# Joining three edits in a Mamba-2 / conformer decoder block: output part, passage to the conformer, and the tail of the scan

### What does this kernel compute?

```python
h = layer_norm(x)                                    # DEPTH is 1
proj = h @ w_in                                      # xs, z, B, C, dt, glu, cgate
y_ssd = rms_norm(ssd(...) * silu(z))                 # 1024 channels, 2 groups of 512
u = glu_a * sigmoid(glu_b)                           # conformer: GLU
v = causal_depthwise_conv(u, w, width 31)            # 1024 channels
y_conf = silu(layer_norm(v)) * silu(cgate)
mix = concat(y_ssd, y_conf) @ w_out + b_out
x1 = layer_norm(alpha * h + mix)                     # affine G1, B1
x2 = layer_norm(alpha * x1 + sigmoid(x1 @ w_gate) * (p @ w_ple))   # affine G2, B2
```

### Which lines change?

1. **Tail of `phase_ssd`.** The taps, `bga` and `bgb` are loaded by POOL in its step s = 5 of `phase_ssd`, ahead of the first output chunks, and the identity `d32x` is built there, both as bf16. For chunks 30 and 31 the gate multiply and the root's chain are on DVE, the scaling of chunk 30 on ACT and that of 31 on DVE.
2. **Passage and gate halves.** All 32 blocks of `W31` are bf16 products 128x1024 on DVE, four per GLU unit, behind one block `W0` of 128x2048; POOL makes none. Inside a bank the four token phases are now the fastest index, so `conv_ev` reads PSUM with a stride of four elements. Sigmoid and multiplication become one SiLU on ACT: `silu_g` from PSUM to `gy`, `silu_n` on all 1024 columns; `gate_m` and `sil` are gone.
3. **`phase_out`.** `g0` is on POOL, `t0` runs a step earlier in ACT's program. `r2a` writes its product back into the bank, `r2b` reads it there, `tm` is gone, and the next projection into that bank waits for `r2b` (`rb`) and no longer for `r2a` (`ra`). `hT_ev` of the first chunk stands ahead of the statistics of the second. The affine of chunk 14 and the last one of chunk 15 are on DVE.

```diff
+            if s == 5:
+
+                e.dma_start(out=g.taps[:, :, :], in_=g.c31s_d[:, :, :]).then_inc(g.tap_ld, 16)
+                for t_, d_ in ((g.bga, g.bga_d), (g.bgb, g.bgb_d)):
+                    e.dma_start(out=t_[:, :], in_=d_[:, :]).then_inc(g.tap_ld, 16)
...
+                e.tensor_copy(out=g.d32x[:, :, :], in_=d32.unsqueeze(2).to_broadcast([128, 32, 4])).then_inc(g.d32_ok, 1)
...
+                    if cs[1] == 31:
+                        continue
...
+        for c in (30, 31):
+            mi = c - 16
+            e.wait_ge(yt_ok, 2 * (mi + 1))
+            e.wait_ge(gz_ok, 2 * (mi + 1))
...
+        newton_stt(e, tkd, rve, y, rtb, 4).then_inc(rms_ok, 1)
+        for gg in range(2):
+            ins = e.tensor_scalar_mul(out=yn[1][:, gg * 512:(gg + 1) * 512], in0=yt[1][:, gg * 512:(gg + 1) * 512],
+                                      scalar1=y[:, 2 + gg:3 + gg])
+        ins.then_inc(yn_last, 1)
...
+            ins = e.activation(out=yn[0][:, gg * 512:(gg + 1) * 512], in_=yt[0][:, gg * 512:(gg + 1) * 512], func=AF.Copy,
+                               scale=rms[1][:, gg:gg + 1])
+        ins.then_inc(yn_ok, 1)
...
-    def w31_part(e, blk, sem):
-        h = blk // 16
-        src = cvo[:, 2 * h, 0:544].rearrange("p (a b) -> p a b", a=16)[:, blk % 16, :]
-        e.tensor_tensor(out=W31[:, blk, :, :], in0=d32[:, :].unsqueeze(1).to_broadcast([128, 34, 32]),
-                        in1=src.unsqueeze(2).to_broadcast([128, 34, 32]), op=ALU.mult).then_inc(sem, 1)
+    def w31_part(e, blk):
+
+        e.tensor_tensor(out=W31[:, blk, :, :, :],
+                        in0=g.taps[:, blk, 4:36].rearrange("p (j s) -> p j s", s=4).unsqueeze(2).to_broadcast([128, 8, 32, 4]),
+                        in1=g.d32x[:, :, :].unsqueeze(1).to_broadcast([128, 8, 32, 4]), op=ALU.mult).then_inc(w31_d, 1)
...
-                            in0=g.PS[4 + G % 2][:, :].rearrange("p (b s c) -> p b s c", b=4, s=4),
+                            in0=g.PS[4 + G % 2][:, :].rearrange("p (b c s) -> p b s c", b=4, s=4),
...
-        def gate_m(n, h):
-            e.wait_ge(sgg_ok, 2 * n + h + 1)
-            if n >= 2 and h == 0:
-                e.wait_ge(yT, n - 1)
-            e.tensor_tensor(out=gy[n % 2][:, h * 512:(h + 1) * 512], in0=g.PS[6][:, :], in1=sgg[:, :], op=ALU.mult).then_inc(g_ok, 1)
...
-            e.tensor_tensor(out=nn[n % 2][:, sl], in0=nn[n % 2][:, sl], in1=sgn[:, :], op=ALU.mult).then_inc(ns_ok, 1)
...
+        e.wait_ge(g.d32_ok, 1)
+        e.wait_ge(g.tap_ld, 48)
+        e.tensor_tensor(out=W0[:, :, :, :], in0=g.taps[:, :, 2:4].unsqueeze(2).to_broadcast([128, 32, 32, 2]),
+                        in1=g.d32x[:, :, 0:2].unsqueeze(1).to_broadcast([128, 32, 32, 2]), op=ALU.mult).then_inc(w31_d, 1)
         for i in range(8):
-            for blk in range(5 * i // 2, 5 * (i + 1) // 2):
-                w31_part(e, blk, w31_d)
+            for blk in range(4 * i, 4 * i + 4):
+                w31_part(e, blk)
...
-                gate_m(n, 0)
                 if q < 3:
                     glu(q + 1, 4 + i)
-                gate_m(n, 1)
-                sil(n, 0)
                 if i < 3:
                     gam(n + 1)
-                sil(n, 1)
 
...
+        def silu_g(n, h):
...
+            e.activation(out=gy[n % 2][:, h * 512:(h + 1) * 512], in_=g.PS[6][:, :], func=AF.Silu).then_inc(g_ok, 1)
...
+        def silu_n(n):
             e.wait_ge(nb_ok, n + 1)
-            if 2 * n + h >= 1:
...
-                sig_g(n, 0)
-                sig_n(n, 0)
-                sig_g(n, 1)
+                silu_g(n, 0)
+                silu_n(n)
+                silu_g(n, 1)
                 if i < 3:
                     norm(n + 1)
...
+        for m in range(4):
+            g0(m)
+        e.wait_ge(const_ld, 64)
+            if t < NP - 2:
+                g0(2 * t + 4)
+                g0(2 * t + 5)
...
-            if m > 0:
-                e.wait_ge(rb, 2 * (m - 1) + nb + 1)
-            e.tensor_tensor(out=tm[nb][:, :], in0=g.PS[6 + nb][:, :], in1=sg[nb][:, :], op=ALU.mult).then_inc(ra, 1)
+            e.tensor_tensor(out=g.PS[6 + nb][:, :], in0=g.PS[6 + nb][:, :], in1=sg[nb][:, :], op=ALU.mult).then_inc(ra, 1)
 
...
-                    e.wait_ge(b1_ok, m + 1)
-                e.scalar_tensor_tensor(out=h1[m % 6][:, sl], in0=h1[m % 6][:, sl], scalar=ALPHA, in1=tm[nb][:, :], op0=ALU.mult,
+                e.scalar_tensor_tensor(out=h1[m % 6][:, sl], in0=h1[m % 6][:, sl], scalar=ALPHA, in1=g.PS[6 + nb][:, :], op0=ALU.mult,
                                        op1=ALU.add).then_inc(rb, 1)
             e.wait_ge(rb, 2 * m + 2)
...
-                stats1(a)
             if t >= 1:
                 hT_ev(p)
             if t < NP:
+                stats1(a)
                 r_add(b, 0)
...
-            if t < NP - 1:
-                g0(a + 2)
-                g0(b + 2)
             if t >= 1:
...
+            if t == NP - 1:
+                e.wait_ge(const_ld, 64)
+                affine(a, n1_ok, a + 1, G1, B1, g1_d, b1_d)
+        affine(NCH - 1, o_ok, NCH, G2, B2, og_d, ob_d)
...
-                e.wait_ge(ra, 2 * (m - 1) + nb + 1)
+                e.wait_ge(rb, 2 * (m - 1) + nb + 1)
```

More of the change, by code:

```diff
@@ L1047, in yn_T @@
             mi = c - 16
-            e.wait_ge(yn_ok, mi + 1)
+            if c < 31:
+                e.wait_ge(yn_ok, mi + 1)
+            else:
+                e.wait_ge(yn_last, 1)
             e.wait_ge(xdt_ok, min(mi + 3 - mi % 2 + 1, 16))
@@ L1613, in phase_out @@
     sg = [sb(nc, st, f"sgC{j}", [128, 512], F32) for j in range(2)]
-    tm = [sb(nc, st, f"tmC{j}", [128, 512], F32) for j in range(2)]
     bst = [sb(nc, st, f"bstC{j}", [128, 2, 6], F32) for j in range(2)]
@@ L1769, in r2b, with affine @@
             stats(h1[m % 6], l2, m)
+        def affine(m, count, first, a, b, sem_a, sem_b):
+            x = h1[m % 6]
+            e.wait_ge(count, first)
+            e.tensor_tensor(out=x[:, :], in0=x[:, :], in1=a[:, :], op=ALU.mult).then_inc(sem_a, 1)
+            e.wait_ge(sem_a, 1)
+            e.tensor_tensor(out=x[:, :], in0=x[:, :], in1=b[:, :], op=ALU.add).then_inc(sem_b, 1)
         e.wait_ge(row_ld, 48)
@@ L1834, in hb @@
         def hb(m):
-            e.wait_ge(b1_ok, m + 1)
+            if m < NCH - 2:
+                e.wait_ge(b1_ok, m + 1)
+            elif m == NCH - 2:
+                e.wait_ge(b1_d, 1)
+            else:
+                e.wait_ge(b1_ok, m)
             if m >= 2:
```

139 lines of the change are left out of this document (68 added, 71 removed).

### Where does the old version spend its time?

One profiled execution on the slowest core, in us unless ns is written; L12 is line 12 of the kernel. 1 busy time (PEld: TensorE's weight loads), 2 busy tenths in 40 slices (PEclk: granted clock), 3 DMA queues, 4 the chain that ended last, 5 costly groups with the idle time before them and its releaser, 6 DMA issues. The chain is left out here.

```text
span 1330.2 us, 20095 instructions; the slowest of 8 cores (1315.6 to 1330.2 us)
## 1 busy us (share of the span) xinstructions
PE 955.9 (72%) x6152; PEld 487.2 (37%) x6250; DVE 768.8 (58%) x1452; ACT 482.3 (36%) x660; POOL 545.0 (41%) x520
## 2 busy tenths in 40 slices
...
GB/s 214 153 140 99 45 20 2 2 4 1 20 18 5 17 18 19 3 127 32 148 22 51 30 34 32 30 35 12 136 13 147 207 66 80 80 79 48 33 32 63
DMA packets 102975, 77.07 MB, mean 58 GB/s; under 512 B 60822, under 2 KB 91798, under 8 KB 102872
## 3 DMA queue, kind: packets, MB, share of 16 engines
...
...
q10 hardware_dynamic: 1152, 0.06, 0.1%
...
## 5 line engine op out<-in xcount | busy, mean ns | idle before, releaser
L906 PE MATMUL bank<-hT_s,W_s 128*128 128x512 bf16 x498 | 130.0, 406 | 35.4 <-DVE raw_s L452 24.7
L1314 POOL TENSOR_TENSOR nn_s<-nn_s,CL_s 128x1024 f32<-128x1024 f32 x16 | 41.6, 2599 | 224.2 <-DVE nn_s L1389 224.2
L1504 PE MATMUL bank<-hT_s,W_s 128*128 128x512 bf16 x490 | 121.9, 400 | 7.2 <-PEq L92 5.9
L1549 PE MATMUL bank<-Wcg_s,hT_s 128*128 128x512 bf16 x251 | 70.5, 428 | 56.3 <-DVE gy_s L1395 55.7
L452 DVE CAST raw_s<-bank 128x512 bf16<-128x512 f32 x88 | 61.3, 697 | 82.9 <-PE bank L906 82.9
L919 PE MATMUL bank<-raw_s,diag_s 128*128 128x512 bf16 x333 | 90.7, 391 | 25.3 <-DVE raw_s L452 13.2
L738 ACT ACTIVATE x_c_s<-bank,c4b_s 128x512 bf16<-128x512 f32 x78 | 53.8, 689 | 129.2 <-PE bank L919 129.0
L906 PEld LDWEIGHTS bank<-hT_s,W_s 128*128 128x128 bf16 x512 | 49.3, 102 | 101.3 <-issue 57.5
L1884 PE MATMUL bank<-W_s,hT_s 128*128 128x512 bf16 x244 | 71.9, 437 | 8.9 <-DVE xr_s L1740 3.8
L1535 PE MATMUL bank<-W_s,ut_s 128*128 128x128 bf16 x1024 | 66.8, 225 | 13.8 <-DMA ut_s<-U_dram 13.8
L382 POOL TENSOR_TENSOR xin_s<-xin_s,gz_s 128x1024 f32<-128x1024 f32 x16 | 34.1, 2129 | 103.3 <-DVE xin_s L586 103.3
...
## 6 DMA issues: line engine op xcount, KB each, us to landing
...
```

The source lines that it names most:

```text
L906: ins = e.matmul(g.PS[0][:, :], lhsT=w, rhs=g.hT[:, q % 4, k, :], start=(k == 0), stop=(k == 7))
L1504: ins = e.matmul(g.PS[bank][:, :], lhsT=W[:, k, i * 128:(i + 1) * 128], rhs=g.hT[:, qq, k, :], start=(k == 0), stop=(k == 7))
L1549: ins = e.matmul(g.PS[6][:, :], lhsT=x[:, k, :], rhs=Wcg[:, k, h * 512:(h + 1) * 512], start=(k == 0), stop=(k == 7))
```

### How long did it take before?

| | us |
|---|---|
| runs | 1370.34, 1328.26, 1332.52 (median 1332.52) |
| profiled execution, its own time | 1331.85 |
| its span (slowest core) | 1330.2 |
| `phase_ssd` | 0 to 639 |
| first eight GLU units | 639 to 702 |
| convolution and gate halves | 702 to 1011 |
| `phase_out` | 1011 to 1330 |
| PE, DVE, POOL, ACT busy | 955.9, 768.8, 545.0, 482.3 |

### Faster or slower?

The edit saved 3.9% of the run time.

The changed kernel takes 1279.91 us (median of four runs) against 1331.84 for the one before; the ratio of the two is 0.961, 95% interval 0.959 to 0.964. That is 52 us faster where 76 were forecast. The profiled execution's span is 1277.8 us.

A forecast was written before the change was run, and what follows sets the result against it. In the output part neither DVE nor PE was a full bound, they wait for one another. The terms, -3.7 - 26.3 + 1.8 + 10 - 12.5 - 45.7 = -76.4, from 1331.85 gave 1255 us; range 1236 to 1286.

The forecast's parts named there:

- blocks at the f32 rate: Rival, passage: broadcast inner runs keep DVE at 1.29 us per block, -7.0 instead of -26.3; 1274 us, chance 0.10.
- drained loads: Rival, gate halves: every switch of function holds ACT for 2.66 us, which comes to +28; 1283 us, chance 0.06.
- a full POOL: Rival, output part: ten POOL operations at 2.75 and some 2.2 of waiting make a 29.7 us step; 1269, chance 0.17.
- Tail, -3.7: Tail of the scan: shorter root and scaling gain 6.1 us, transposes and evacuations in a row cost 2.4.
- Passage, -26.3: Passage: DVE starts at 639.4, a GLU unit costs 4.2 us, the last starts at 674.2; 26.3 us gained.
- the last near 674: Sign in the passage that the forecast is right: the last GLU unit on DVE starts near 674 us.
- `conv_ev` with its stride, +1.8: Passage: strided PSUM reads cost the last token group's four evacuations 0.43 us more each; 0 to +1.8, taken as +1.8.
- Gate halves, +10 and the 3.9 us of PE's wait: Gate halves, q = 0 to 2: two table loads per n, +10 us; PE's wait for POOL's product after q = 2 goes, -4.
- Last gate half, -8.6: Gate half of q = 3: no GLU, so no alternation of functions; 45.5 us become 36.9.
- Output part, -45.7: Output part: five steps save 34.5 us, the step before them 7.7, the end 3.5.
- PE is the bound, just ahead of POOL: Output part: PE needs 27.3 us a step, POOL 23.5 to 26.8, DVE 18.4.
- the slow PSUM bank: Rival, output part: writing the product back into its PSUM bank is slow, at 3.5 us each 1348 us; chance 0.02.

### Why the prediction held, and where it missed

The direction and the range held; 76 us were forecast and 52 came. That 1280 lies in the range is in part luck: its slow end, 1286, was there for blocks at the f32 rate, drained loads and a full POOL, and none of the three occurred. Step by step:

- *Tail, -3.7:* -3.6, and each part as priced: root 2.2 for 2.4, scaling 1.33 for 1.3, the evacuations +2.3 for +2.4.
- *Passage, -26.3:* -15.2. The price of a block (0.68, measured 0.62), the start of the first unit and the rest per unit were right. The step that failed is "Ahead of the first unit stand `W0` and four blocks. Each further unit costs four blocks plus what two units show apart from the blocks": it took the sum of DVE's instructions for the time of a unit and left out that DVE may write the third result only when the first is stored. The taps' late landing was itself a sign that the DMA engines were full there. The change took away the wait on that flood, and the next one who waited on it came up: 10.5 of the 11 us. The sign "the last near 674" came true by accident, 674.90: the first unit began at 635.87, nine earlier than in the forecast, and the wait took that up.
- *`conv_ev` with its stride, +1.8:* nothing. It takes 0.69 as before, so the 1.12 of the GLU unit is not the price of a strided read.
- *Gate halves, +10 and the 3.9 us of PE's wait:* +4.9 together, forecast +6. Two loads of 1.28 and 10.14 per n, forecast 10.1, and PE's wait is gone. But the price of a load is not its length: half of them taken away gave back 1.8 us a group. The rival of the drained loads is refuted: a load starts 0.02 us behind the activation before it, and the sigmoid 1.29 us after its load began. The Trainium skill (ScalarE: Activation LUTs, section What ACT_TABLE_LOAD costs) puts a drain of some 1380 ns beside the load of 1283; the load agrees with these rows, and no drain shows in them.
- *Last gate half, -8.6:* -9.3.
- *Output part, -45.7:* -27.5, and the step that failed is "PE is the bound, just ahead of POOL", with the DVE time of 18.4 under it. PE's 27.3 is what the loop needs, as the run with G0 behind the chains shows (27.4). But it holds only if PE waits for nothing except `r2b`, and in the changed kernel PE also waits 2.7 us a step for the evacuation, and runs at the lower clock behind it. DVE's 18.4 was a sum of durations as if they stood alone; three operations of the chain took 2.2 us each for 0.16. The rival "POOL becomes the bound" gave 29.7 a step, near the 30.8, but by another mechanism: POOL waits 3.1 to 3.7 us twice in a step. It isn't full (77 of 100 us, 1090 to 1190); it stands where DVE's chain has to pass. Of the 45.7, the five steps gave 21.4 for 34.5, the steps ahead of them 2.3 for 7.7, and the end 3.8 for 3.5.
- *The other rivals:* blocks at the f32 rate (0.62 each) and the slow PSUM bank (0.64 per operation) are out by the rows; the loop did shrink, by half of what was forecast.

What I didn't see at all is the value of the moved evacuation, 2.4 us a step; and what I priced highest there, G0 off DVE at 4.9 of DVE's time a step, cost 0.8. The two errors had opposite signs, which made the sum look better than its terms.

What the rows show of the output part is this: `r2b` with two inputs in SBUF takes 2064 ns in the median beside POOL, with one 678; `r2a` and `r_add`, which have a PSUM operand, never take over 700 and 692; and the length of DVE's operation doesn't matter, as one on two columns is held up (2.2 us for 0.16) like one on 512 (2.06 for 0.68). The rule for two inputs stands in the Trainium skill (SBUF — State Buffer, section Who interferes with whom): a DVE instruction with two inputs in SBUF contends with a GpSimd instruction (POOL here) that reads SBUF, and one with at most one SBUF input does not, unless it runs in a mode that takes both port pairs. The rows agree for `r2b`. Of the operations with one SBUF input the chain's L1748 and L46 were held up all the same and the statistics were not; which mode they run in no run shows.
